# Recurrent decoder trunk on eight cores: token blocks of 512, 512, 512, 384 and 128 plus samples, and eight weight slots cast DRAM to DRAM ahead of their stage

**Trace summary.** The page is one execution under the profiler, slowest core; times in us unless marked ns, Lnnn a source line. Parts: engine busy times, 40 slices in busy tenths (PEclk is TensorE's granted clock), DMA queues, the critical chain, the costliest instruction groups (busy, mean ns, idle before and its releaser), DMA issues.

```text
span 2423.4 us, 38391 instructions; the slowest of 8 cores (2396.3 to 2423.4 us)
## 1 busy us (share of the span) xinstructions
PE 1955.3 (81%) x11356; PEld 1034.6 (43%) x11356; DVE 1528.8 (63%) x3139; ACT 991.1 (41%) x1767; POOL 223.6 (9%) x253
## 2 busy tenths in 40 slices
PE   2446668569888888798999879979997998998697
PEld 0223334335444444343455434434443454444354
DVE  5786876345476654556775664588767647566825
ACT  3323323153534245435353643534235634623433
POOL 2126434700000000000000000000000000000000
PEclk9767888889988998899899989989999999999899
DMA  9742857797939997673155366416655684455553
GB/s 184 201 120 91 201 152 180 177 252 247 267 102 212 222 250 199 252 241 133 63 194 184 119 242 216 153 67 212 215 209 173 214 267 167 154 205 177 199 206 125
DMA packets 131396, 451.07 MB, mean 186 GB/s; under 512 B 50432, under 2 KB 73216, under 8 KB 83584
## 3 DMA queue, kind: packets, MB, share of 16 engines
q1 hardware_dynamic: 118224, 385.72, 46.5%
q0 software_dynamic: 12976, 62.90, 16.0%
HBM read 417.63 MB, written 90.70 MB: 210 GB/s over the span
## 4 chain that ended last, share of the span: by engine, by line
PE 51%; DVE 18%; DMA 15%; issue 8%; ACT 5%; SPq 1%; POOL 1%; DVEq 1%; ACTq 0%; POOLq 0%
PE pd L542 21%; PE pd L806 12%; PE pm L609 6%; PE pm L542 5%; DMA wD<-wf 4%; DMA wM<-wb 3%; DMA wD<-wb 2%; DMA wb<-wD 2%; DVE FR L1575 2%; DVE hnM L1494 2%; DVE FR L1388 1%; PE pn L554 1%; DVE tD L1388 1%; DMA h<-xT 1%; DVE h L2031 1%
## 5 line engine op out<-in xcount | busy, mean ns | idle before, releaser
L542 PE MATMUL pd<-hnD,wD 128*128 128x384 bf16 (+1 forms) x3040 | 614.5, 356 | 46.3 <-DVE tD L2016 14.4
L806 PE MATMUL pd<-hid,wD 128*128 128x384 bf16 (+1 forms) x2560 | 519.2, 360 | 46.9 <-DMA wD<-wf 38.2
L542 PEld LDWEIGHTS pd<-hnD,wD 128*128 128x128 bf16 x3040 | 298.0, 100 | 321.1 <-issue 85.5
L806 PEld LDWEIGHTS pd<-hid,wD 128*128 128x128 bf16 x2560 | 255.0, 101 | 281.2 <-issue 81.6
L1249 ACT ACTIVATE rr<-pd 128x384 bf16<-128x384 f32 (+1 forms) x320 | 167.9, 530 | 268.5 <-PE pd L542 216.9
L542 PE MATMUL pm<-hnM,wM 128*128 128x384 bf16 (+1 forms) x1120 | 239.0, 369 | 39.7 <-DVE FR L1388 16.5
L1388 DVE TENSOR_TENSOR tD<-pd,rsD 128x384 f32<-128x384 f32 (+1 forms) x240 | 146.1, 611 | 196.7 <-PE pd L806 148.7
L609 PE MATMUL pm<-wM,hnM 128*128 128x512 bf16 x816 | 198.2, 394 | 25.6 <-DMA wM<-wf 11.8
L1232 ACT ACTIVATE sqD<-h 128x384 bf16<-128x384 f32 (+1 forms) x200 | 114.0, 572 | 251.4 <-DVE h L1392 128.1
L1388 DVE TENSOR_TENSOR hid<-rr 128x384 bf16<-128x384 bf16 (+1 forms) x160 | 67.4, 422 | 199.9 <-ACT rr L1249 199.7
L542 PEld LDWEIGHTS pm<-hnM,wM 128*128 128x128 bf16 x1120 | 113.1, 103 | 149.8 <-issue 66.5
(11 more groups left out here) (310 smaller groups left out, 2609.2 us busy)
## 6 DMA issues: line engine op xcount, KB each, us to landing
wD<-wb SPq DMA_DIRECT2D x160, 1024.0 KB, 6.0
wM<-wb SPq DMA_DIRECT2D x82, 1024.0 KB, 7.6
wD<-wf POOLq DMA_DIRECT2D x40, 1024.0 KB, 15.2
wb<-wD SPq DMA_DIRECT2D x40, 1024.0 KB, 12.4
wM<-wf POOLq DMA_DIRECT2D x13, 1024.0 KB, 17.7
wb<-wM SPq DMA_DIRECT2D x13, 1024.0 KB, 17.4
FR<-xT SPq DMA_DIRECT2D x6, 768.0 KB, 9.0
h<-xT SPq DMA_DIRECT2D x3, 1536.0 KB, 18.3
```

The lines of the kernel that those rows point to most:

```text
L542: mm = pe.matmul(ps[0:m, 0:n], w[:, k, o:o + m], src[:, k, so:so + n], start=(k == 0), stop=(k == nk - 1))
L806: mm = pe.matmul(ps[:, 0:n], w[:, k, :], hid[:, k, 0:n], start=(k == 0), stop=(k == 15))
```

**Timings so far.**

| | us |
|---|---|
| median of 3 runs | 2424.36 (2422.39 to 2515.08) |
| profiled execution, its own time | 2424.99 |
| span of its slowest core (core 3) | 2423.4 |
| TensorE matmul busy | 1955.3 (81%) |
| VectorE busy | 1528.8 (63%) |
| ScalarE busy | 991.1 (41%) |
| GpSimd busy | 223.6 (9%) |
| DMA, mean | 186 GB/s |

**Computes.**

```python
def trunk(x, p, pos, ab_state, cd_state, prm):
    ...
    for i in range(DEPTH):
        j = i // 2
        hn = rmsnorm(h, prm['norm_mix'][i])
        if i % 2 == 0:
            out, *st = ab_mixer(hn, pos, ...)     # z = hn @ w_in (1024 x 4104), conv, mLSTM and retention, @ w_out
        else:
            out, *st = cd_mixer(hn, lb_all[i], ...)   # z = hn @ w_in (1024 x 2560), HGRN2 and S5 scan, GLU, @ w_out
        h = h + out
        hn = rmsnorm(h, prm['norm_ff'][i])
        h = h + jnp.matmul(jnp.square(jax.nn.relu(jnp.matmul(hn, prm['w_ff1'][i]))), prm['w_ff2'][i])
        gate = jax.nn.sigmoid(jnp.matmul(rmsnorm(h, prm['norm_ple'][i]), prm['w_ple_gate'][i]))
        h = h + gate * jnp.matmul(p[i], prm['w_ple_proj'][i])
    y = rmsnorm(h, prm['norm_final'])
```

**Patch.** The blocks become 512, 512, 512, 384 and 128 plus 128 samples. Of the slots of the first dense part, numbers 3 to 10 (EARLY) are no longer cast into the ring and written back: GpSimd's queue casts them from wf to the bf16 copy wb in DRAM, two after each of the mixer's ring loads, during the first mixer. The ring then loads them from that copy, as in later blocks. ENDN lists the block lengths in eights (512, 384 and 128 tokens) for which the S5 scan's carry over a block is tabled, and the strings in ORDER, left out here, are made anew for the new blocks.

```diff
--- before.py
+++ after.py
@@ -11,7 +11,7 @@
 AX = mybir.AxisListType
 
 TM = 512
-SBS = [(0, 384, False), (384, 384, False), (768, 512, False), (1280, 512, False), (1792, 256, True)]
+SBS = [(0, 512, False), (512, 512, False), (1024, 512, False), (1536, 384, False), (1920, 128, True)]
 NB = len(SBS)
 LB = NB - 1
 NTOK = 2176
@@ -24,7 +24,8 @@
 I2P = 1.0 / (2 * PI)
 HEADS = {"m": 0, "r": 4, "h": 8}
 RING = {"D": 3, "M": 3}
-ENDN = (48, 64, 32)
+EARLY = range(RING["D"], RING["D"] + 8)
+ENDN = (64, 48, 16)
 
 PV = {}
 _o = 0
@@ -62,38 +63,38 @@
 LANES = "DMQHefbc"
 ORDER = {
     "pe":
...
     "act":
...
     "dve":
...
     "sp":
...
     "pool":
...
 }
 
 
@@ -112,13 +113,15 @@
     kind = step[0]
     if kind == "ld":
         return "e" if step[1] == "D" else "f"
+    if kind == "pc":
+        return "f"
     if kind == "wb":
         return "b" if step[1] == "D" else "c"
     if kind == "hx":
         return "H"
     if kind in ("q0", "qr", "qb", "qc", "qd", "q1", "qp"):
         return "Q"
-    if kind in ("oj", "f1", "f2", "pl", "pl2", "nf", "pt"):
+    if kind in ("oj", "on", "f1", "f2", "pl", "pl2", "nf", "pt"):
         return "D"
     return "M"
 
@@ -296,9 +299,9 @@
             after.setdefault(pos, []).append((X, i + RING[X]))
     steps = [("hx", 0)]
     steps += [("ld", "M", i) for i in range(RING["M"])]
-    before = {}
+    before, early = {}, list(EARLY)
     for (X, i), pos in begun.items():
-        if seq[X][i][1] == 0 and seq[X][i][0][0] != "s5":
+        if seq[X][i][1] == 0 and seq[X][i][0][0] != "s5" and not (X == "D" and i in EARLY):
             before.setdefault(pos, []).append((X, i))
     for pos, (X, step, used) in enumerate(flat):
         for x in sorted(before.get(pos, ())):
@@ -306,6 +309,8 @@
         steps.append(step)
         for x in sorted(after.get(pos, ())):
             steps.append(("ld",) + x)
+            if x[0] == "M" and len(early) > 0:
+                steps += [("pc", early.pop(0)) for _ in range(min(2, len(early)))]
         if step == ("mp", 0, 7):
             steps += [("ld", "D", i) for i in range(RING["D"])]
     where = {}
@@ -366,6 +371,7 @@
         w_cast = {X: [counter("wc_%s%d" % (X, i), 16) for i in range(RING[X])] for X in "DM"}
         w_load = {X: [counter("wl_%s%d" % (X, i), 16) for i in range(RING[X])] for X in "DM"}
         w_back = {X: [counter("wo_%s%d" % (X, i), 16) for i in range(RING[X])] for X in "DM"}
+        early_cast = [counter("ec%d" % i, 16) for i in range(2)]
         x_in, hx_in = [counter("x_in%d" % i, 16) for i in range(2)], [counter("hx_in%d" % i, 16) for i in range(2)]
         pos_in, p_in, ms_in, x0_in, s5_in = [counter(n, 16) for n in ("pos_in", "p_in", "ms_in", "x0_in", "s5_in")]
         conv_in, conv_out = counter("conv_in", 16), counter("conv_out", 16)
@@ -482,6 +488,10 @@
 
         def bankM(*key):
             return pm[slot("M", *key)]
+
+        def written(X, i):
+            name, b = seq[X][i]
+            return b == 0 and name[0] != "s5" and not (X == "D" and i in EARLY)
 
         def wslot(name, b):
             X, i = where[(name, b)]
@@ -2184,11 +2194,11 @@
 
             def ld(X, i):
                 name, b = seq[X][i]
-                if b == 0 and name[0] != "s5":
+                if b == 0 and name[0] != "s5" and not (X == "D" and i in EARLY):
                     return
                 if i >= RING[X]:
                     sp.wait_ge(*at("wfree", X, i - RING[X]))
-                    if seq[X][i - RING[X]][1] == 0 and seq[X][i - RING[X]][0][0] != "s5":
+                    if written(X, i - RING[X]):
                         yield
                         sp.wait_ge(*at("wo", X, i - RING[X]))
                 if name[0] == "s5":
@@ -2391,7 +2401,7 @@
             lane = {x: walk(x) for x in LANES}
             for x in turns("sp"):
                 next(lane[x])
-            for c in (*y_out, conv_out, *state_out, *stage_out, rest_out, u_out, a_out, *w_back["D"], *w_back["M"]):
+            for c in (*y_out, conv_out, *state_out, *stage_out, rest_out, u_out, a_out, *early_cast, *w_back["D"], *w_back["M"]):
                 sp.wait_ge(*c.own())
             for e in ("pe", "act", "dve", "pool"):
                 sp.wait_ge(*at("end", e))
@@ -2408,16 +2418,22 @@
 
             def ld(X, i):
                 name, b = seq[X][i]
-                if b > 0 or name[0] == "s5":
+                if b > 0 or name[0] == "s5" or X == "D" and i in EARLY:
                     return
                 if i >= RING[X]:
                     pool.wait_ge(*at("wfree", X, i - RING[X]))
-                    if seq[X][i - RING[X]][1] == 0 and seq[X][i - RING[X]][0][0] != "s5":
+                    if written(X, i - RING[X]):
                         yield
                         pool.wait_ge(*at("wo", X, i - RING[X]))
                 n = SLOTS[name]
                 pool.dma_start(out=wr[X][i % RING[X]][:, 0:n], in_=D["wf"][ROW[name]][:, 0:n]).then_inc(*w_cast[X][i % RING[X]].up())
                 mark(w_cast[X][i % RING[X]], "w", X, i)
+
+            def pc(i):
+                name, b = seq["D"][i]
+                n = SLOTS[name]
+                pool.dma_start(out=wb[ROW[name]][:, 0:n], in_=D["wf"][ROW[name]][:, 0:n]).then_inc(*early_cast[i % 2].up())
+                mark(early_cast[i % 2], "wo", "D", i)
 
             def pt(b, L):
                 tok0, NP, has_s, NT = sizes(b)
@@ -2528,6 +2544,8 @@
                 kind, a = step[0], step[1:]
                 if kind == "ld":
                     yield from ld(*a)
+                elif kind == "pc":
+                    pc(*a)
                 elif kind == "pt":
                     pt(*a)
                 elif kind == "q0":
```

More of the change, by code:

```diff
@@ L64 @@
     "pe":
[L65 to L72, removed]
@@ L73 @@
-        "D6MD2M14D7M173D",
-    "act":
[L75 to L81, removed]
@@ L82 @@
-    "dve":
[L83 to L90, removed]
@@ new lines @@
+        "5H34b14c210e108f96M16Q7M3Q20M5Q6M3Q13D4M3DM2DM7D2M8D2M5D8QM5D2M4DM7DM4DM3DMDM4D2M5QM2Q2DQ3M4D11M5Q5MD7M3Q4MDM3DM3D7MD10M3D6M5Q4MD2M3Q4D2M18DM5D35M5Q3D"
+        "3Q12D5M11D6M5D5Q2MDM5Q10D7M4D12M25DM40D4M2D6MDM3D4M4DM7D6M7D4M14D2M9D2M9D6M2D6M11D7M3D3MD2MD4MDMD5M5D5M4D10M27D3M13D2MD2M2D2MDM5D2MDM16D2M4D2MD2MDMDMD"
+        "2MDM3D2MD3MD2MD7MD2MD7M2D5MD3MD4MD4M2D3M2D4M22D10M6DM2DMDM3DM4DMDM3DM8D4M2DM6D8M7DMDM2D2MD4MD2M3D2M4D6M2D13M5D3M3D2M3D2M3D2M15D2MDMD3M8DMD4M3D2M3D5M4D"
+        "6M2DM16DMD2M2DM2DM6D6M4D4M4D2M3D2M5D6M3D3MD4M6D2MDMDMD6M2D2MD2M2D2MD4M2D2M4D3M3D2M18D6MD2M2D2M3D4M2D2M2D2M2D2M6DMD2M9D2M3D5M22DMD2M5D4MD2MD7M2D5M6D3MD"
@@ new lines @@
+        "4MD2M2DM10D7M3D6MD4MD2M2D2MD2MDM3D3MDMD4MD3MD4M3D8M10D5M16D6M3D3M3D2M3D2M3D2M16D6M2DMD4M4DM4D2M8D4M10D7M5D5M31D6M4D3MDM5DM2DM10D2M10DMD8MDMD5MD4MD8M2D"
+        "3MD5M4D3MD2M8D4MD6M18D3M3D2M3D2M3D2M3DM6D4M7DM9D5M5DMD3M23D2MD2M2DMD6M6DM2D2MDM10D4MD2MD4M3D4M2D2MDMD3M11D4M5D2M2DMDM2D2M2D7MD2M3D12M4DMD5MD4M2DMD6M2D"
+        "2M4D6M2D2M10DM9D8M3DM6D8M3DM13D7MDM7D7M2D3M4D2M4D2M3D2M10D2M2D2M2D7M3D3M2D4M5D6M3DM7DM5D2M4DM11DM10D6M24DM2D3M4DM2DM4D2M3DMD9M14D3M2D3M2DM9D2M2D4M3D2M"
+        "4D3M4D2M14D4M3D2M3DM3DM2D4M3D2MD2MD2M3DM12D7M5D6M8DM6D4M5D7M4DMD3M17DM6D6M2DMD2MDM4DMDM3D2MD7M5D8M3DM11DM3D2M10D8M3DM6D8M2DM16D7M5DM3DM12D3M5D5M2D7M17"
@@ new lines @@
+        "3D",
+    "act":
+        "5H14c34b210e108f3MQ2MQ4M2QM3Q2MQ22M2Q3MQ5M2Q6MQ6M2Q2MQMQ2M2Q6M2QM6Q12MQ6M2Q5MQ2M3Q4MQ8M4Q5MQ3M6D2MD2M2D2M2DM4D5QM4DMDMD2M3D2M2D9M4Q3MQ13M4Q6MQM9DM3D3M"
+        "3D2MD4M3D7M4QMDQ7D32M4QMQ4D2M2D2MD6M2DM2D4QM2D3QM2DM6D20M5DMDM3DM2D8M6DM2D2M2DM16D4M4D2M10D2MD2M4D3M2D3MD7MD5MD2M2D4M2D3M4DM2D2M2D2M2D13M10DM6D2M2D2M2"
+        "DMDM5D2MD21M10D4M3D4M2D2MDMD4M2D2MD3MDMD2M2D3M2D7M2DM4D11MDM6D3M6D3MDM5D3MDM2D2MD4MD3MD13M3D2MD2MD2MDM3D4MD4M5D4M2D2M2D6M3D6M2DM2D6M17D2M4D2M3D15MD5MD"
+        "2MD5MDMD2M2D2M2D4MD4M4D7M4D2M2D2M2DM2DM3DMDMDMD7MD2MDM2D2M2D3M2D4M2DM6D4MD3MD2M2D4MD14M12D11M3DM2D4MD2MD4M3D3MDMD3MDM2D8M2D4MD2MDM3D2M2DMD5M2D4M3D2M3D"
+        "M3D8MDM5D2M3D5M3D2M13D2M6D2M4D24M9DMD2MDM3D2M2DM2DM5D4MD8MD2MD2MD2MDMDMD2MDM2D8M3D5M4D3M4D3M4DM3D4M5DMD4MDMD4M6D5M4DM3D4M3D13M9DMD2M3D11MDM3D3MD3M2D4M"
+        "4D5M2DMD4M2DMD3MDM2D2M3D8M3DMDM3D2M3D2M3DM6D2MD2MD23M9D4M7D2M10D2M14D2M6D3M3D2MD9MDMD2M2DMD2MDMD2M2D2M3D4M4D2M2DM4DM2D7M3D2MDMDM3D2MD8MD4MDMD8MDM2DMDM"
+        "2DM7D4M2D4M14D2M4D3MD7M5D6MD5M3D5M2DM3D4M3DM6D3M10DM5D8M83D",
@@ new lines @@
+    "dve":
+        "Q14c210e5H108f34b4Q11M3Q19M3Q3MQ9MQ5MQ6MQ10MQ2MQ6MQ6M2QMQ6MQ4M3Q5MQ8MQM2Q26M3Q19D15M2D3QM4D2M2DM4D2M2D4M2D4M2DM3Q2D2M2D3M6D15M2D5M3Q6M6D10M2D14M2D3M2D"
+        "M3Q2M2DM2D2M4DM2D35M2D3Q8D6M2DM8D5Q14D20M7D2M4DM4D2M2D5M2DM4DM2D3M2D2M14D3M4DM2DM2D2M2D2M2D2M8D4M4D2M4D3M12D16M4D7MD3M3D5M3D2M2D2MDM3D2M2D4M4DMD12M27D"
+        "11M4D2M2DM2DM2D6M4D3M2D2M4D2M2D3M2D3M2D4M2D7M2D6M2D6M2D10M2D6M2D2M4D6M4D3M2D2M2DM2D2M2D3M4D5M4D2M6D6M5D2MD4M3D2MD13MD7M13D13M4D6M4D3M2D4M2D6M4D6M2D7M2"
+        "DM4D2M2DM4D3M10D4M4D2M4D2M4D17M2D3M2D7M2D5M2D5M4D2M2D4M2DM7D8MD4M15D11M8D2M2D3M2DM2DM4D8M2D2M2D3M6D3M2D7M2D5M2D10M4D8M4D6M4DM2D5M2D3M2D2M2D2M2D2M2D5M2"
```

(12 more changed lines are left out.)

**Estimate beforehand.** No single engine was taken to bound the whole kernel; TensorE sets the pace in the last blocks, casts and table work in the first two. First six stretches plus 105, last five minus 164: net minus 59, 2365 us, range 2325 to 2415.

**After the run.** The kernel now needs 0.83% less time.

| | before | after |
|---|---|---|
| undisturbed runs, us | 2422.07 to 2424.72 | 2403.80, 2406.03, 2409.67 |
| ratio | 1 | 0.9917, 95% interval 0.9888 to 0.9946 |
| profiled execution, span of its slowest core | 2423.4 | 2408.1 |
| cores, lowest to highest span | 2396.3 to 2423.4 | 2361.9 to 2408.1 |

(Executions in which one die as a whole ran slower are left out of the ratio.) The change made the kernel 0.8% faster, about 20 us, where 59 us were forecast. New blocks alone, early casts alone and the eight casts in one burst ran on a third chip, the placements of single casts on the second. Each ratio is against the kernel before on the same chip, and only the first chip has a trace of that kernel.

The account below looks back on a forecast made before the run.

Parts of the forecast that it names:

- the credit of 20 to 30 us for the casts: First dense stage: eight of its 21 slots take the short path, their casts falling in the first stretch; 20 to 30 us.
- the short path: First dense stage: a load of the bf16 copy, 6.0 us, instead of a cast, 15.2, and its write-back, 12.4.
- the first, saturated 100 us: Start of the first stretch, behind which the eight moved casts were to fall mostly.
- the last five stretches: 243 to 190, 227 to 215, 233 to 205, 185 to 150, 126 to 90: minus 164 us.
- the first six: First six stretches, with more tokens, less the credit in the second: plus 105 us.
- the token term of 34 us: Work of 256 tokens moves from the last blocks, where TensorE sets the pace, into the first two; 34 us.
- Stretch 4 of the table: Fifth stretch, counted from 0: forecast to go from 248 to 250 us.
- stretch 5: Sixth stretch, counted from 0: forecast to grow from 200 to 215 us.
- stretch 6: Seventh stretch, counted from 0: forecast to shrink from 243 to 190 us.
- busy 86 to 89%: TensorE's share of busy time in the kernel before, claimed for the stretches after the fourth.
- the price of 243 us: Time of a stretch with dense 512 and mixer 512, used to sum the forecast by stretches of like shape.
- The way it could have been slower: VectorE and latency bind early stretches: first four +200 us, late ones return 120; about 2500 us; slower by over 2% 0.07.

**Why the prediction was wrong.**

The forecast was 2365 us, 59 us less than before, out of two terms: 34 us from moving the work of 256 tokens out of the last blocks into the first two, and about 25 us from eight weight slots cast ahead of the first dense stage. Measured was 0.9917 of the time before, about 20 us, on the first chip and 0.9836, about 40 us, on a second. The sign was right; the size was off, and 2365 was missed by 40 us.

**The main cause.** All of the gain comes from the new blocks and the program order made for them, which no run separates; the early casts, as the change places them, brought none. With the new blocks alone, on a third chip, the kernel took 0.9812 of the time before (0.9792 to 0.9832). With the early casts alone on the old blocks it took 1.0221, 54 us more, nearly all in the first stretch (217 to 269). In the changed kernel they lengthen the first stretch (the first mixer and tables) from 249 to 269 us and shorten the second (the first dense part) from 326 to 311 or 308, means over the cores: 3 to 5 us lost in these two where 25 were credited. By the ratios the whole kernel lost between nothing and 1% (0.9812 against 0.9836 and 0.9917).

**The step that failed** was the credit of 20 to 30 us for the casts. It rested on two things. That the short path helps the dense stage was right with the new blocks: 15 to 18 us came back in the second stretch. That the casts would fall mostly behind the first, saturated 100 us, and the unspoken rest, that they cost nothing there, was wrong. Four of the eight were issued at 72 and 83 us, inside the saturated time. The time behind it had room on average (without the casts the DMA engines are 37 and 45% busy from 100 to 150 and from 150 to 200 us), but the casts come in pairs, each pair next to one of the mixer's own casts. The engines then stood at 100 and 96%, an early cast took 47.8 us to land, and the mixer's casts 31.6 instead of 17.1 (in the first 300 us). TensorE waited 42 us for them between 100 and 300 us, and ScalarE 73 us for small copies of the S5 tables to DRAM. That the cost lies in the placement was shown both ways: with all eight issued at once the first stretch became 296 us, with TensorE, VectorE and ScalarE wholly idle from 200 to 250 us and the DMA engines 100% busy; with the same eight spread out one by one, the last three of them at 235 us and later, it was 248 us, and the kernel took 0.9762, 16 us less than the change itself on the same chip. Beside the new blocks alone (0.9812, on another chip) that is a gain of about 12 us, so the casts are worth something once they stand apart, if less than the 20 to 30 credited. Four single casts, all issued by 130 us, left the first stretch at 246 us and the kernel at 0.9777. Whether it is the pairing or the number of casts before 200 us that costs was not told apart. I had priced the work of the casts but not what shares the DMA engines with them: write-backs that free the ring, and a table copy that an in-order engine waits for.

**The second loss, on one chip,** I had not thought of at all: on cores 2 and 3 of the profiled execution TensorE's granted clock was 0.81 from 615 to 776 us, while it was 1.00 on cores 0 and 1. In 80 us they did 355 matmuls instead of 441, their third stretch took 245 and 250 us where the mean on the second chip is 225, and the slower of them set the time. On the second chip core 3 ran at 1.00 there, and the ratio was 0.9836. So of the 40 us between the forecast of 2365 and the 2405 measured, about 20 go with the chip, or with the moment, which was not told apart; that it was the clock is seen in the one execution that was traced. The other 20 are what is left of two errors: the casts missed their 25 us by 25 to 30, and the blocks alone gave 45 us (2433 to 2388, on their chip) where 34 were forecast.

**What was right.** TensorE does 11356 matmuls before and after on the profiled core, so the work was only moved. Its busy time of 1957.3 us against 1955.3 contains the low clock on core 3; on the second chip that core was busy 1931.9 us, so there some 23 us came back as a higher mean granted clock (0.920 against 0.910), which the forecast did not count. In the traces of the new blocks alone the last five stretches, forecast to shrink by 164 us, shrank by 156 (sums of means over the cores, 1018 to 862); the first six, without the credit forecast to grow by 130 us, grew by 120 (1390 to 1510). So the token term of 34 us came to 36 by these means, which set a trace of the first chip against one of the third; timed on one chip, by its slowest core, it came to 45. It came near partly by luck: single stretches were off by more than the sum. Stretch 4 of the table was forecast at 250 and took 218, stretch 5 at 215 and took 241, stretch 6 at 190 and took 203. Two readings behind them were wrong. TensorE was not busy 86 to 89% in all the later stretches of the kernel before: in stretches 5 and 7 it was 93 and 91% (185.81 of 200 and 206.92 of 227 us), so stretch 5 had little idle time to take in more work. And the mixers do not keep to the stretches in which the table has them. In stretch 6 of the kernel before (1410 to 1653 us), which gave the price of 243 us for a dense part and a mixer of 512 tokens each, part of the mixer's matmuls are on 384 columns and belong to the mixer of the next stretch (duration in ns, least, median and most; first and last start):

```profile
L542 PE MATMUL pm<-hnM,wM x64: 326/326/527, 1575.6 to 1610.7; 128*128 128x384 bf16 x64
```

With the new order, stretch 4 has a dense part and a mixer of the same sizes and layers in the table and took 218 us. How much of the difference (249 to 218 in the means) is mixer work that moved was not worked out.

**The way it could have been slower**, that the first four stretches grow by the full third of their tokens and the late ones starve on weights, did not happen. The first four grew from 955 to 1049 us with the blocks alone, a tenth, and TensorE's idle time in the last stretch stayed where it was (17 us of 126, 16 of 96) with a third fewer tokens. In stretch 8, where the dense part of the short last block runs, it did grow, from 21 to 40 us; waits for weights are 3 of the 21 and 10 of the 40.

**What to carry to other kernels.**

A stretch with DMA engines half idle on average is not free for large transfers: ask which small or ring-freeing transfers land in it, and which in-order engine waits for them. Put such casts in one at a time and spread them out; here that alone took 16 us off the kernel with the same eight casts. When work is moved between blocks, the sum over stretches can come out nearer than its parts: here 34 us were forecast and 36 to 45 measured, while single stretches were off by up to 32. Check in the trace which work a stretch really holds before its length is used as a price, and price every extra term by what it collides with.

**What the runs showed of the hardware.**

- Casts from DRAM to DRAM are sensitive to what they meet, for 1 MB written from 2 MB read: in the median 47.8 us to landing in pairs, 55.4 in a burst of eight, 25.0 spread out. Of the spread ones the five issued by 151 us took 24 to 36 us and the three after 230 us 10 to 14. The cast queue's share of the 16 DMA engines was 16.5% of 2387.3 us without early casts and 17.8% of 2408.1 us with pairs, for the same 62.90 MB, 35 us more of engine time for eight slots that changed their path (17.5% of 2384.8 us on the second chip, 23 more); spread out it was 17.1% of 2371.8 us, 12 us more.
- A 128 KB copy on GpSimd's queue behind eight such casts took 87.5 us to land; one issued half a microsecond earlier on SyncE's queue took 36.5, and one issued before the casts 2.7.
- A DMA issue itself can block the queue's program: SyncE needed 25.5 us in the changed kernel (19.9 on the second chip), and 37.1 us with the burst, to issue one load of 256 KB that took 0.46 us with the new blocks alone and with the casts spread out.
- Two cores of a die can be granted 0.81 while the other two have 1.00, with TensorE at least 99% busy on all four (79.6 to 80.0 of 80 us, from 620 to 700 us).
